# Attention filler in another order, conv taps spread over later pieces, key norms as the scale of the exponential

### What does this kernel compute?

```python
h = rms_norm(x, norm1_g)
(cb, cc, cv, fq, fk, fv, xq, ga, gb, gc, ff) = split_cols(h @ w_in)
y_conv = cb * (causal_conv3(cc * cv, conv_w) + conv_b)      # 1024 channels
fq = rms_norm(fq.reshape(b, s, 8, 128), fox_q_g)            # per head
fk = rms_norm(fk.reshape(b, s, 8, 128), fox_k_g)
c = cumsum(log_sigmoid(ff + fox_f_bias))                    # one decay per head
logits = fq @ fk.T / sqrt(128) + c[query] - c[key]          # causal mask
y_fox = softmax(logits) @ fv
...                                                         # memory cross-attention, merge,
...                                                         # output projection, SwiGLU FFN
```

### What does the change do?

A key tile is copied, not normalised, into its bf16 tile as soon as its squares are taken. The sum of squares of a key tile is computed by four one-column matmuls that put it on the keys' partitions, the logarithm and exponential run on 128x4, and the result is the per-partition scale of the attention's exponential. Both gains and the factor 1/sqrt(128) go into the query's normalisation. The filler order becomes key, conv C gate, conv value, query, conv B gate, and the three taps are queued one, two and three pieces behind the conv value (in the last head two of them one piece behind and the third two behind). Cut to its core:

```diff
@@ -98,10 +98,10 @@
         chunk = []
         if u < len(units):
             k = ("kq", b, 0) + units[u]
-            chunk += [("mm", k), ("sq", k)]
+            chunk += [("mm", k), ("sq", k)] + ([("kqn", k)] if units[u][0] == 0 else [])
         if u > 0:
             k = ("kq", b, 0) + units[u - 1]
-            chunk += [("ss", k), ("rln", k), ("rs", k), ("kqn", k)]
+            chunk += [("ss", k), ("rln", k), ("rs", k)] + ([("kqn", k)] if units[u - 1][0] == 1 else [])
         out.append(chunk + decay.get(u, []))
     return out
 
@@ -120,16 +120,26 @@
 
     def unit(which, T):
         k = ("kq", b, h + 1, which, T)
-        add(k, [(0, [("sq", k)]), (2, [("ss", k), ("rln", k)]), (3, [("rs", k), ("kqn", k)])])
+        if which == 0:
+
+            add(k, [(0, [("sq", k), ("kqn", k)]), (2, [("ss", k), ("rln", k), ("rs", k)])])
+        else:
+            add(k, [(0, [("sq", k)]), (2, [("ss", k), ("rln", k)]), (3, [("rs", k), ("kqn", k)])])
 
     for T in range(4):
         k = (b, h, T)
         if h < 7:
...
         add(("cc",) + k, [(0, [("ccev", k)])])
+
+        taps = [("tap2", k)], [("tap1", k)], [("tap0", k)]
+        if h < 7:
+            behind = [(1, taps[0]), (2, taps[1]), (3, taps[2])]
+        else:
+            behind = [(1, taps[0] + taps[1]), (2, taps[2])]
+        add(("cv",) + k, [(0, [("uhead", k), ("umul", k)])] + behind)
         if h < 7:
             unit(1, T)
-        add(("cv",) + k, [(0, [("uhead", k), ("umul", k), ("tap2", k), ("tap1", k), ("tap0", k)])])
         add(("cb",) + k, [(0, [("yconv", k)])])
...
         elif kind == "rln":
             end = k if k[0] == "kq" else k[:3] + (1,) + k[3:]
-            take(step, "tmp", next_of("tmp01", (0, 1)), ("kqn", end))
+            if k[0] != "kq" or k[3] == 1:
+                take(step, "tmp", next_of("tmp01", (0, 1)), ("kqn", end))
...
-        cols = sb("cols", [128, 38], F32)
+        cols = sb("cols", [128, 39], F32)
+
+        key_scale = sb("key_scale", [128, 2 * NT], F32)
         fb_b = sb("fb_b", [128, 8], F32)
...
+
+        def key_scales(h, T):
+            return key_scale[:, (h % 2) * NT + T * 4:(h % 2) * NT + T * 4 + 4]
...
+                    if k[0] == "kq" and k[3] == 0:
+                        for i in range(4):
+                            m = nc.tensor.matmul(bank[place[step]][:, i:i + 1],
+                                                 lhsT=sqs[place[tiles[0]]][:, i * 128:(i + 1) * 128],
+                                                 rhs=ones_bf[:, 0:1], start=True, stop=True)
+                        m.then_inc(sem["ss"], 1)
+                        continue
                     group(bank[place[step]][:, 0:n], [(ones_bf[:], sqs[place[tile]][:, 0:n]) for tile in tiles],
                           sem["ss"])
...
+                    if k[0] == "kq" and k[3] == 0:
+                        _, b, h, _, T = k
+                        if h >= 2 or b:
+                            e.wait_ge(*at("exp", (b, h - 2, 39) if h >= 2 else (b - 1, h + 6, 39)))
+                        act(out=key_scales(h, T), in_=bank[place[("ss", k)]][:, 0:4], func=AF.Ln, scale=1.0 / 128,
+                            bias=EPS).then_inc(sem["rln"], 1)
+                        continue
                     act(out=tmps[place[step]][:, 0:n], in_=bank[place[("ss", k)]][:, 0:n], func=AF.Ln,
                         scale=1.0 / 128 if k[0] == "kq" else 1.0 / 256, bias=EPS).then_inc(sem["rln"], 1)
                 elif kind == "rs":
                     n = NMEM if k[0] == "mk" else 512
+                    e.wait_ge(*at("rln", k))
+                    if k[0] == "kq" and k[3] == 0:
+                        t = key_scales(k[2], k[4])
+                        act(out=t, in_=t, func=AF.Exp, scale=-0.5).then_inc(sem["rs"], 1)
+                        continue
                     t = tmp_of("rln", k)
-                    e.wait_ge(*at("rln", k))
...
                     e.wait_ge(*at("qk", k))
+                    e.wait_ge(*at("rs", ("kq", b, h, 0, j // 4)))
                     if free:
                         e.wait_ge(*at(*free))
                     act(out=pbs[place[step]][:, c0:512], in_=bank[place[("qk", k)]][:, c0:512], func=AF.Exp,
-                        scale=SCALE_FOX, bias=bias_all[:, i, h:h + 1]).then_inc(sem["exp"], 1)
+                        scale=key_scales(h, j // 4)[:, j % 4:j % 4 + 1], bias=bias_all[:, i, h:h + 1]).then_inc(sem["exp"], 1)
...
-                    nc.vector.tensor_copy(out=cols[:], in_=bank[5][:, 0:38]).then_inc(sem["colsev"], 1)
+                    nc.vector.tensor_copy(out=cols[:, 0:38], in_=bank[5][:, 0:38]).then_inc(s_rawcols, 1)
+
+                    e.wait_ge(s_rawcols, 1)
+                    nc.vector.scalar_tensor_tensor(out=cols[:, 38:39], in0=col(32), scalar=SCALE_FOX, in1=col(33),
+                                                   op0=ALU.mult, op1=ALU.mult).then_inc(sem["colsev"], 1)
...
-                        dst, g, n = kq_tile(b, which, h)[:, tcols(T)], col(33 if which == 0 else 32), 512
+                        dst, g, n = kq_tile(b, which, h)[:, tcols(T)], col(38), 512
...
+                    if what == "kq" and which == 0:
+
+                        e.wait_ge(*at("mm", k))
+                        e.wait_ge(*at("sq", k))
+                        nc.vector.tensor_copy(out=dst, in_=bank[place[("mm", k)]]).then_inc(sem["kqn"], 1)
+                        continue
                     e.wait_ge(sem["rs"], nth[("rs", r[1])])
                     nc.vector.scalar_tensor_tensor(out=dst, in0=bank[place[("mm", k)]][:, 0:n], scalar=g,
                                                    in1=tmps[place[r]][:, 0:n], op0=ALU.mult, op1=ALU.mult).then_inc(
```

More of the change, by code:

```diff
@@ L533, in build_program @@
         s_consta, s_constb = semaphore("dconstA"), semaphore("dconstB")
+        s_rawcols = semaphore("s_rawcols")
         s_ones, s_ident = semaphore("s_ones"), semaphore("s_ident")
```

### What does the profiler show before the change?

One profiled execution on the slowest core, in us unless ns is written; L12 is line 12 of the kernel. 1 busy time (PEld: TensorE's weight loads), 2 busy tenths in 40 slices (PEclk: granted clock), 3 DMA queues, 4 the chain that ended last, 5 costly groups with the idle time before them and its releaser, 6 DMA issues.

```text
span 3170.5 us, 46500 instructions; the slowest of 8 cores (3149.4 to 3170.5 us)
## 1 busy us (share of the span) xinstructions
PE 2969.9 (94%) x16258; PEld 1440.1 (45%) x16258; DVE 1022.6 (32%) x1721; ACT 1293.6 (41%) x2214; POOL 222.6 (7%) x269
## 2 busy tenths in 40 slices
PE   6998999999999899989989999899999998999999
PEld 3454545444444444434434445454444443444444
DVE  3334444223344322122213444442233443221121
ACT  5666666323451333044205666662234513330110
POOL 0000000001000001011000000000010000010110
PEclk9999999999999999999989999999999999999999
DMA  8422201336413877786553121003364127676943
GB/s 171 61 21 28 21 8 14 34 45 84 48 18 41 180 119 117 144 152 123 108 95 41 22 27 21 11 11 34 43 85 48 19 41 180 120 116 135 126 71 105
DMA packets 271536, 228.82 MB, mean 72 GB/s; under 512 B 9258, under 2 KB 241360, under 8 KB 271312
## 3 DMA queue, kind: packets, MB, share of 16 engines
q0 software_dynamic: 236688, 136.35, 36.5%
q1 hardware_dynamic: 33696, 89.14, 8.7%
q10 hardware_dynamic: 928, 0.35, 0.1%
HBM read 328.59 MB, written 33.55 MB: 114 GB/s over the span
## 4 chain that ended last, share of the span: by engine, by line
PE 87%; DMA 5%; DVE 3%; issue 2%; ACT 2%; DVEq 0%; POOL 0%; SPq 0%; ACTq 0%; POOLq 0%
PE bank L820 69%; PE bank_tr L820 6%; PE bank L890 4%; PE bank L873 3%; PE bank L733 3%; DMA xt<-x 2%; DMA W<-w_in 1%; DVE R L1156 1%; DMA out<-xt 1%; DMA W<-w_ffn_out 1%; PE bank_tr L840 1%; PE bank_tr L733 1%; PE bank L898 0%; DVE tmp L1236 0%; ACT pb L1016 0%
## 5 line engine op out<-in xcount | busy, mean ns | idle before, releaser
L820 PE MATMUL bank<-R,W 128*128 128x512 bf16 x4424 | 1045.6, 380 | 12.0 <-ACT tmp L1056 11.2
L820 PEld LDWEIGHTS bank<-R,W 128*128 128x128 bf16 x4424 | 428.8, 98 | 503.6 <-issue 16.6
L1016 ACT ACTIVATE pb<-bank,bias_all 128x512 bf16<-128x512 f32 (+3 forms) x640 | 387.8, 623 | 283.8 <-PE bank L877 143.0
L820 PE MATMUL bank<-VYC,W 128*128 128x512 bf16 (+1 forms) x1600 | 363.5, 371 | 0.0
L820 PE MATMUL bank<-R,VYC 128*128 128x512 bf16 x1472 | 332.1, 381 | 3.0 <-ACT tmp L1056 3.0
L1022 ACT ACTIVATE tmp<-bank 128x512 f32<-128x512 f32 x192 | 114.7, 597 | 460.1 <-PE bank L820 459.9
L1056 ACT ACTIVATE tmp<-bank 128x512 f32<-128x512 f32 x176 | 104.7, 597 | 459.1 <-PE bank L820 458.8
L820 PE MATMUL bank<-W,R 128*128 128x512 bf16 x1024 | 244.0, 394 | 46.3 <-DMA W<-w_in 23.6
L890 PE MATMUL bank<-VYC,pb 128*128 128x129 bf16 x2176 | 229.7, 221 | 51.0 <-DVE tmp L1171 37.0
L1269 DVE TENSOR_TENSOR VYC<-bank,tmp 128x512 bf16<-128x512 f32 x176 | 121.7, 691 | 479.7 <-PE bank L820 395.6
L890 PEld LDWEIGHTS bank<-VYC,pb 128*128 128x128 bf16 x2176 | 171.6, 98 | 188.8 <-issue 70.5
(11 more groups left out here) (117 smaller groups left out, 2613.2 us busy)
## 6 DMA issues: line engine op xcount, KB each, us to landing
xt<-x SPq DMA_DIRECT2D x64, 512.0 KB, 7.1
W<-w_in POOLq DMA_DIRECT2D x64, 512.0 KB, 10.0
VYC<-w_ffn_in POOLq DMA_DIRECT2D x46, 512.0 KB, 13.3
W<-w_ffn_in POOLq DMA_DIRECT2D x42, 512.0 KB, 10.9
out<-xt SPq DMA_DIRECT2D x32, 512.0 KB, 6.9
Q<-out SPq DMA_DIRECT2D x64, 256.0 KB, 3.4
out<-Q SPq DMA_DIRECT2D x64, 256.0 KB, 3.4
W<-w_ffn_out POOLq DMA_DIRECT2D x22, 512.0 KB, 8.2
```

The lines of the kernel that those rows point to most:

```text
L820: m = nc.tensor.matmul(out, lhsT=l, rhs=r, start=(i == 0), stop=(i == len(pairs) - 1))
L1016: act(out=pbs[place[step]][:, c0:512], in_=bank[place[("qk", k)]][:, c0:512], func=AF.Exp, scale=SCALE_FOX, bias=bias_all[:, i, h:h + 1]). ...
```

### How long did it take before?

| | |
|---|---|
| time, median of 3 | 3171.57 us |
| profiled execution: time | 3172.04 us |
| its span (slowest core; all cores 3149.4 to 3170.5) | 3170.5 us |
| TensorE matmuls busy | 2969.9 us (94%) |
| ScalarE busy | 1293.6 us (41%) |
| VectorE busy | 1022.6 us (32%) |
| chain that ended last | PE 87%, DMA 5%, DVE 3%, issue 2%, ACT 2% |

### Did it help?

Faster: a run takes 2.8% less time than it did.

The changed kernel takes 3089.2 us (median of all four executions); its ratio to the kernel before is 0.9724, with a 95% interval of 0.9689 to 0.9758. That is 2.8% faster, some 88 us, and just under the lower end of the predicted range.

A forecast was written before the change was run, and what follows sets the result against it. TensorE was taken to set attention's pace, held up by VectorE. Savings of 35, 8 and 20 us made 63, less 8 for returning waits, about 55 us net: 3117 us predicted, between 3090 and 3150 us.

The forecast's parts named there:

- The cause: In attention, TensorE waits in two places for VectorE work queued behind a whole set of conv taps: 37.0, 23.6 and 11.6 us.
- single taps in the queue: In VectorE's queue in attention, single conv taps would stand instead of three; no separate size given.
- Waits at block ends: First value product of a new query block, waiting for the previous block's outputs to be normalised: 20 of 37 us go.
- Waits on the query tile: Half group opening a key projection, waiting for VectorE to empty the query projection's bank: 48 waits go nearly whole, 35 us.
- The slow restart: After each of 48 projection waits, four matmuls take 1.02 us, not 0.86; saving 48 x 0.16 = 8 us.
- Waits that come back: Some TensorE waits return elsewhere, above all at the value product on the exponential; 8 us taken off the gain.
- The key norms: Key sum of squares: one 0.22 us matmul becomes four one-column matmuls with a weight load each; counted as even.
- ScalarE to have less to do: Shorter logarithm and exponential take work off ScalarE, 41% busy and rarely the releaser; they add little.
- The rival: Key copy blocks output normalisation at most block ends, small matmuls cost twice; about 3190 us; slower by over 2%: 0.04.

### Why was the prediction right in direction and too small?

**The cause.** The gain comes from VectorE's queue, as forecast. Before the change three conv taps stood in it at once, about 2 us of work behind a 0.7 us product, and what TensorE needed next stood behind them: at block ends, where the first value product of a new query block waits for the last block's output to be normalised, and at the query tile, whose normalisation empties a bank for the next key projection. With the new filler order and the taps queued later, and the keys normalised as before, the two attentions (from the first to the last value product of each of a core's two sequences) took 835.6 us on one core, against 916.9 before and 835.2 with the whole change.

**Neither half alone was enough.** With the order changed alone the two attentions took 881.7 us. TensorE then waited 28.7 us for the next VectorE step of a block end, the copy of the transposed output that frees a score bank, which had come to stand right behind the taps. With the taps queued later in the old order they took 869.7 us: the taps ran in a row all the same, 15.2 us of the wait at block ends stayed, and the copy cost 15.0 us. Both runs only moved the burst; a finer spread in the old order was not run. With both changes and the key norms 1.4 and 7.6 us remain of the two old waits, and the copy costs 3.7 us, outside the attentions on core 0. The prediction expected single taps in the queue; at 50 of 64 places the three still run in a row, and what helped is that the normalisations and copies that TensorE waits for came ahead of them. It treated the two waits as separate sums and did not see that a moved burst meets another wait.

**Waits at block ends: the step that failed, under-sized.** The prediction took 20 of the 37 us to go, "because a single tap can still stand in front of a reciprocal". At 14 block ends two taps do stand in front, but in the trace of the changed kernel the second of them was over at 329.18 us and the reciprocals began at 329.63, when TensorE had delivered the sums to be inverted. 1.4 us were left, so the term was 35.6 us.

**Waits on the query tile: right, somewhat over-sized.** 35 us were expected to go nearly whole, and 27.6 us went (35.2 to 7.6), 24.3 of them in the two attentions (30.7 to 6.4).

**The slow restart: about right in size.** It was put at 48 x 0.16 = 8 us, read off four matmuls in 1.02 us behind a wait and 0.86 us otherwise. They are no slower behind a wait. In the timeline of the kernel before, behind a wait and in running work:

```profile
432.73 1.02 PE L820 MATMUL bank_tr<-R 128*128 128x512 bf16 x4 [0.94 <-DVE R L1156]
433.59 0.22 PE L890 MATMUL bank<-VYC,pb 128*128 128x129 bf16 x1
...
434.73 1.03 PE L820 MATMUL bank<-R,W 128*128 128x512 bf16 x4
435.59 0.39 PE L890 MATMUL bank<-VYC,pb 128*128 128x129 bf16 x4
```

Both groups take as long by these records, and the next instruction starts 0.86 us into either. What a wait costs beyond its own row is the last 0.16 us of the work ahead of it, which nothing overlaps. There are 41 waits fewer in the two attentions (76 before, 35 after), which makes 6.6 us by this estimate.

**The clock: left out.** The prediction had no term for it. On one core six stalls in the attentions were followed by a stretch at 1.2 GHz instead of 2.4 that cost 1.7 us each, and two such stretches reached into the attentions from just ahead of them: 13.0 us in all. In the changed kernel that core has none.

**Waits that come back: almost none.** 8 us were taken off because waits would return, "at the value product on the exponential above all". That wait was 14.0 us before and after; within the two attentions it grew by 0.7 us.

**The accounting.** All of it on core 0, in us, on the attentions' 81.7. TensorE's idle time fell by 57.8: 35.6 at block ends and 24.3 at the query tile, less some 2 for small waits that grew. Its busy time fell by 23.9: 13.0 by the clock, some 6.6 by the overlap that waits no longer cost, and 4.6 by the smaller key sums. The forecast of 55 was too low by the block ends (15.6), the clock (13.0), the waits that did not return (some 6) and the key sums (4.6), and too high by the query tile (10.7) and the restarts (1.4). The slowest cores' spans lie 88.6 us apart, 3170.5 and 3081.9; core 0 itself gained 83.6, as another core was the slowest before, by 5.0 us.

**The key norms: even, but not for the reason given.** The prediction set four small matmuls equal to the one large. They are much cheaper: 0.08 us against 0.22, as the chain of the changed kernel has it:

```profile
335.77 0.08 PE bank L852 x4
...
343.78 0.22 PE bank L750
```

Four of them also make TensorE busy less, 4.6 us over the two attentions, but with the other two parts in place the attentions became only 0.4 us shorter by it; with order and taps as before the key norms were worth some 6 us beyond the clock. The prediction also took ScalarE to have less to do, and it has more. The exponential has become dearer with the scale as an operand. The same 223 full exponentials of the first attention, before (group of instructions: busy us and mean ns of one):

```profile
L1016 ACT ACTIVATE pb<-bank,bias_all 128x512 bf16<-128x512 f32 x223 | 148.7, 686 | 81.0 <-PE bank L873 65.9 <-PE bank L877 14.4
```

and after:

```profile
L1052 ACT ACTIVATE pb<-bank,bias_all,key_scale 128x512 bf16<-128x512 f32 x223 | 170.3, 776 | 66.1 <-PE bank L897 54.9 <-PE bank L901 9.6 <-PE bank L914 0.8
```

90 ns on each of 640 is 57 us of ScalarE, more than the shorter logarithms and exponentials save: ScalarE is busy 302.8 us in the first attention, not 294.9. The Trainium skill, in "ScalarE: Activation LUTs", section "What ACT_TABLE_LOAD costs", states that each per-partition operand adds about 93 ns to an activation; this trace agrees with 90 ns. In the last head, where TensorE waits for exponentials, the single waits are 0.63 us, against 0.54 with the old key norms. That gives back about 0.7 us per attention, and seven waits of 0.45 us instead of 0.36 on the query tile give back 0.6 us more; they were not added up to the whole.

**The rival.** A slower kernel was thought possible by the key copy holding VectorE's queue up at most block ends. It did not happen: with the key norms alone, order and taps as before, the wait on the normalised output was 38.4 us against 37.0, and the kernel was 0.65% faster.

### What carries over to other kernels?

When a long group of work is queued at once on an in-order engine, its cost lies in what stands behind it. Moving the group can just hand the wait to the next consumer, as the new order alone did here (28.7 us at the copy of the transposed output). Queueing its parts later in the program need not split it: read from the trace what then runs between the parts and what has come ahead of them. Count a stall of TensorE with what follows it, the lost overlap and a possible stretch at the lower clock, and not by its idle time alone. A per-partition scale on an activation is not free, and work taken off TensorE (4.6 us here) brings nothing where its waits grow by as much.

### What did the hardware show that was not expected?

Stalls of 2.0 to 3.0 us in an otherwise busy TensorE were followed, in some cases and not in others, by about 3.4 us at a granted clock of 0.50. On core 0 of the kernel before one stall of 2.56 us was followed by such a fall and three others of 2.55 and 2.56 us were not. Its attentions had six falls behind stalls; with only the key norms changed and stalls of the same length there were none to six, depending on the core. With only the filler order changed there were 9 to 13 falls per core, although the stalls were shorter: 2.3 us at most against 2.9.

The exponential of 128x512 took 90 ns longer, 776 against 686 ns, for a scale read from a column in place of a constant.
